# Expert loop of a streaming-encoder block: a fourth item size of 32 rows, and whole-row gathers and scatters

**Trace summary.** One profiled execution on the slowest core, in us unless ns is written; L12 is line 12 of the kernel. 1 busy time (PEld: TensorE's weight loads), 2 busy tenths in 40 slices (PEclk: granted clock), 3 DMA queues, 4 the chain that ended last, 5 costly groups with the idle time before them and its releaser, 6 DMA issues.

```text
span 1515.5 us, 26332 instructions
## 1 busy us (share of the span) xinstructions
PE 1379.8 (91%) x8012; PEld 689.1 (45%) x8013; DVE 505.4 (33%) x1482; ACT 243.5 (16%) x408; POOL 129.0 (9%) x141
## 2 busy tenths in 40 slices
PE   6999999999489999999999899899989989887786
PEld 6997666679323433444443333333333333322222
DVE  5734443433523222222243232322322332223222
ACT  5422555221201000000010000100000000000000
POOL 1000001000011001000010101101011110100001
PEclk9999999999689999999999999999999999988888
DMA  9340032225467669999999999999999999999995
GB/s 308 100 129 29 14 98 87 81 87 222 181 245 291 257 253 399 379 393 351 413 353 415 411 414 403 409 417 409 415 411 411 407 410 415 410 410 413 416 415 187
DMA packets 94048, 464.91 MB, mean 307 GB/s; under 512 B 8488, under 2 KB 32968, under 8 KB 44856
## 3 DMA queue, kind: packets, MB, share of 16 engines
q1 hardware_dynamic: 81440, 434.14, 71.2%
q0 software_dynamic: 11696, 29.65, 7.4%
q10 hardware_dynamic: 872, 0.57, 0.1%
HBM read 449.23 MB, written 15.09 MB: 306 GB/s over the span
## 4 chain that ended last, share of the span: by engine, by line
DMA 42%; PE 26%; issue 2%; DVE 1%; SPq 1%; DVEq 0%; POOL 0%; ACT 0%; POOLq 0%; ACTq 0%
DMA ring<-in_w_gate_up_dram 22%; DMA ring<-in_w_down_dram 20%; PE PJ L1496 16%; PE SBK L1496 8%; PE TT L1549 1%; PE TT L1629 1%; DVE work L1141 0%; SPq L406 0%; SPq L353 0%; DVEq L353 0%; DVE work L1130 0%; SPq L403 0%; DVE work L1170 0%; DVE work L1172 0%; PE TT L1469 0%
## 5 line engine op out<-in xcount | busy, mean ns | idle before, releaser
L1496 PE MATMUL PJ<-ring,work 128*64 128x512 f32 (+2 forms) x3264 | 629.2, 538 | 73.1 <-DMA ring<-in_w_gate_up_dram 54.0
L1496 PEld LDWEIGHTS PJ<-ring,work 128*64 128x64 f32 (+2 forms) x3264 | 207.0, 134 | 423.7 <-issue 338.2
L1496 PE MATMUL SBK<-ring,work 128*64 128x512 f32 (+2 forms) x1632 | 297.3, 522 | 1.4 <-DVE work L1179 1.4
L1496 PEld LDWEIGHTS SBK<-ring,work 128*64 128x64 f32 (+2 forms) x1632 | 105.8, 132 | 188.9 <-issue 174.1
L1141 DVE COPY work<-PJ 128x256 f32<-128x256 f32 (+1 forms) x66 | 29.5, 489 | 288.3 <-PE PJ L1496 288.3
L524 POOL DMA_INDIRECT out_dram<-work,plan_i x42 | 66.2, 1577 | 616.5 <-issue 349.2
L735 ACT ACTIVATE work<-PJ 128x256 f32<-128x256 f32 (+1 forms) x66 | 25.4, 436 | 434.5 <-PE PJ L1496 434.5
L753 ACT ACTIVATE work<-SBK,plan_w 128x512 f32<-128x512 f32 (+2 forms) x42 | 27.7, 681 | 354.0 <-PE SBK L1496 354.0
L509 POOL DMA_INDIRECT work<-h_rows,plan_i x44 | 44.2, 1005 | 381.6 <-issue 208.6
L1284 PE MATMUL PJ<-w_hi,hT_hi 128*128 128x256 f32 x256 | 73.4, 287 | 0.0
L1284 PE MATMUL PJ<-w_lo,hT_hi 128*128 128x256 f32 x256 | 73.1, 286 | 0.0
(11 more groups left out here) (239 smaller groups left out, 1259.7 us busy)
## 6 DMA issues: line engine op xcount, KB each, us to landing
ring<-in_w_gate_up_dram SPq DMA_DIRECT2D x256, 1024.0 KB, 7.7
ring<-in_w_down_dram SPq DMA_DIRECT2D x128, 1024.0 KB, 7.4
raw<-in_w_in_dram SPq DMA_DIRECT2D x18, 1024.0 KB, 8.5
raw<-in_w_out_dram SPq DMA_DIRECT2D x4, 1024.0 KB, 6.6
work<-in_x_dram SPq DMA_DIRECT2D x4, 512.0 KB, 5.2
raw<-in_w_branch_b_dram SPq DMA_DIRECT2D x2, 1024.0 KB, 5.7
work<-rel_rows POOLq DMA_DIRECT2D x8, 256.0 KB, 4.1
raw<-in_w_branch_a_dram SPq DMA_DIRECT2D x2, 1024.0 KB, 5.5
```

What stands on the lines that cost most here:

```text
L1496: ins = mm(dst[j * b:(j + 1) * b, off + col:off + col + n], lhs[:, off + c * P + j_in * b:off + c * P + (j_in + 1) * b], w[:, j * W + col: ...
```

**Old kernel.**

| | us |
|---|---|
| median of 3 executions (lowest, highest) | 1517.74 (1517.22, 1518.24) |
| the profiled execution's own time | 1517.29 |
| its span in the profile | 1515.5 |
| PE busy | 1379.8 (91%) |
| DVE / ACT / POOL busy | 505.4 / 243.5 / 129.0 |
| mean granted TensorE clock | 0.962 |
| chain that ended last: DMA / PE | 42% / 26% |
| hardware queue of the weights: bytes, share of 16 engines | 434.14 MB, 71.2% |
| software queue (gathers, scatters): packets, bytes, share | 11,696, 29.65 MB, 7.4% |

**Task.**

```python
# x: (1, 512, 1024) float32
x = x + merged @ w_out[l]                     # attention and gated-MLP branches, merged
h2 = rms_norm(x, norm2_g[l]).reshape(512, 1024)
# router: logits = h2 @ router_w + router_b; top 4 of 32 experts; softmax over the four
# each expert, for its own tokens:
gate, up = split(xb @ w_gate_up[e] + b_gate_up[e])        # 1024 -> 2 x 1024
act = (clip(up, -7, 7) + 1) * (min(gate, 7) * sigmoid(1.702 * min(gate, 7)))
y = act @ w_down[e] + b_down[e]                           # 1024 -> 1024
out[token] += y * weight                                  # summed over the four experts
```

**Patch.** An item of at most 32 tokens becomes a size of its own, with one block of 32 and one round of turns instead of two; the semaphores that count rounds are raised by two in that one round. Gathers and scatters of every size now move whole rows of 4 KB, one DMA each, onto as many partitions as the size has rows. So PE turns eight slices of `size` rows, the fold is done when DVE reads them from PSUM, and ACT unfolds the results in 128/b copies per block. The plan gets a third set of one-hot rows, one for whole rows beside those for the folded weights.

```diff
-    SIZES = {64: [(64, 0)], 96: [(64, 0), (32, 512)], 128: [(128, 0)]}
-    ROUNDS = {64: [(0, 0, 256), (0, 256, 256)], 96: [(0, 0, 512), (1, 0, 256)], 128: [(0, 0, 512), (0, 512, 512)]}
+    SIZES = {32: [(32, 0)], 64: [(64, 0)], 96: [(64, 0), (32, 512)], 128: [(128, 0)]}
+    ROUNDS = {32: [(0, 0, 256)], 64: [(0, 0, 256), (0, 256, 256)], 96: [(0, 0, 512), (1, 0, 256)], 128: [(0, 0, 512), (0, 512, 512)]}
...
             with eng.If(count < 65):
-                body(64)
+                with eng.If(count < 33):
+                    body(32)
+                with eng.Else():
+                    body(64)
+                eng.nop()
...
+        def per_round(size):
+            return 2 // len(ROUNDS[size])
+        def through_round(item, size, n_):
+            return item * 2 + per_round(size) * (n_ + 1)
...
                 def go(size):                                    # gather
-                    blocks = SIZES[size]
-                    for n_, (b, off) in enumerate(blocks):
-                        nc.gpsimd.indirect_dma_start(
-                            out=xg[:, off:off + D * b // P], out_offset=None, in_=folded(h2_rows, b),
-                            in_offset=bass.IndirectOffsetOnAxis(ap=plan_i[:, n_:n_ + 1], axis=0)) \
-                            .then_inc(gathered, 32 // len(blocks))
+                    nc.gpsimd.indirect_dma_start(
+                        out=xg[0:size, :], out_offset=None, in_=h2_rows[:, :],
+                        in_offset=bass.IndirectOffsetOnAxis(ap=plan_i[0:size, 0:1], axis=0)).then_inc(gathered, 32)
...
+                    nc.gpsimd.indirect_dma_start(                # scatter, also one for each size
+                        out=out_rows[:, :], out_offset=bass.IndirectOffsetOnAxis(ap=plan_i[0:size, 6:7], axis=0),
+                        in_=yrow[0:size, :], in_offset=None, compute_op=ALU.add).then_inc(scattered, 32)
...
                     for n_, (b, off) in enumerate(SIZES[size]):  # ACT, results
-                        w = D * b // P
-                        last = nc.scalar.activation(yrow[:, off:off + w], YD[:, off:off + w], ACT.Copy,
-                                                    scale=plan_w[:, 6 + n_:7 + n_])
+                        w, row = D * b // P, 64 * n_
+                        for j in range(P // b):
+                            own = slice(j * b, (j + 1) * b)
+                            last = nc.scalar.activation(yrow[row:row + b, j * w:(j + 1) * w], YD[own, off:off + w],
+                                                        ACT.Copy, scale=plan_w[own, 6 + n_:7 + n_])
...
-                for n_, (b, _) in enumerate(blocks):             # DVE, plan
+                for n_, of_block in enumerate({32: (whole, of_first_32), 64: (whole, of_64), 96: (whole, of_64, of_32),
+                                               128: (whole,)}[size]):
                     for t in range(T):
                         nc.vector.tensor_scalar(onehot[:, n_, t, :], of_block, pos[:, t, bass.ds(e, 1)], None,
                                                 ALU.is_equal)
...
-                x_, y_ = (a[:, off:off + w].rearrange("p (c j n) -> p c j n", j=J, n=b) for a in (xt, YD))
+                x_ = xt[:, off:off + w].rearrange("p (c j n) -> p c j n", j=J, n=b)
+                y_ = YD.rearrange("p (j c n) -> p c j n", j=J, n=P)[:, :, :, 64 * n_:64 * n_ + b]
...
-                for n_ in range(2):                              # PE, plan
+                for n_ in range(3):
...
-                    for b, off in SIZES[size]:                   # PE, turn_in
-                        for c in range(KD * b // P):
-                            at = slice(off + c * P, off + (c + 1) * P)
-                            last = nc.tensor.transpose(YD[:, at], xg[:, at], ident[:])
+                    for k in range(KD):
+                        last = nc.tensor.transpose(YD[:, k * P:k * P + size], xg[0:size, k * P:(k + 1) * P],
+                                                   ident[0:size, 0:size])
...
-            EARLY = {64: 3, 96: 2, 128: 2}
-            MIDDLE = {64: 4, 96: 4, 128: 3}
+            EARLY = {32: 3, 64: 3, 96: 2, 128: 2}
+            MIDDLE = {32: 4, 64: 4, 96: 4, 128: 3}
```

More of the change, by code:

```diff
@@ L190, in block_kernel @@
         slots_32 = region(8, 640, P)
-        more_64 = region(8, 1536, P)
-        more_32 = region(8, 1664, P)
-        onehot = region(8, 1024, 512).bitcast(BF16).rearrange("p (b t n) -> p b t n", b=2, t=T)
+        slots_first_32 = region(8, 832, P)
+        more_first_32 = region(1, 1024, P)
+        more_64 = region(8, 1792, P)
+        more_32 = region(8, 1920, P)
+        onehot = region(8, 1024, 768).bitcast(BF16).rearrange("p (b t n) -> p b t n", b=3, t=T)
         wTe = region(6, 1024, 512)
@@ L220, in block_kernel @@
         tile_0 = sb("tile_0", [P, T])
-        copy_no = sb("copy_no", [P, 2])
         plan_i = sb("plan_i", [P, 8], I32)
@@ L247, in block_kernel @@
         YD = SBK[:, :, :].rearrange("p b n -> p (b n)")
-        found_at = TT[:, 1008:1008 + 2 * VALS]
+        found_at = TT[:, 1008:1008 + 3 * VALS]
         arrived = [sem(f"arrived{j}") for j in range(SLOTS)]
@@ L323, in by_rows @@
                 eng.nop()
+        def per_round(size):
+            return 2 // len(ROUNDS[size])
+        def through_round(item, size, n_):
+            return item * 2 + per_round(size) * (n_ + 1)
         def turned_at(size, n_):
-            return (512 * n_, 512 * n_ + 256) if size == 64 else (0, 512)
-        def folded(rows_, b):
-            return rows_.rearrange("s (j n) -> (s j) n", j=P // b)
+            return (512 * n_, 512 * n_ + 256) if size <= 64 else (0, 512)
         def each_item(eng, body):
@@ L484, in _ @@
             for table_, base, pattern in ((slots_128, 0, [[1, S]]), (slots_64, 0, [[0, 2], [1, 64]]),
-                                          (slots_32, 64, [[0, 4], [1, 32]])):
+                                          (slots_32, 64, [[0, 4], [1, 32]]), (slots_first_32, 0, [[0, 4], [1, 32]])):
                 link(nc.gpsimd.iota(table_, pattern=pattern, base=base, channel_multiplier=0,
@@ L488, in _ @@
             link(nc.gpsimd.memset(region(8, 1024, 1024), 0.0))
-            for j in range(4):
-                link(nc.gpsimd.memset(copy_no[32 * j:32 * j + 32, 0:1], float(j // 2)))
-                link(nc.gpsimd.memset(copy_no[32 * j:32 * j + 32, 1:2], float(j)))
             link(nc.gpsimd.iota(iota_e, pattern=[[1, E]], base=0, channel_multiplier=0,
@@ L734, in go @@
                             act.wait_ge(up_used, item * KD + KD)
-                        nc.scalar.activation(gs[:, o:o + w], PJ[:, 0, o:o + w], ACT.Copy).then_inc(gs_ready, 1)
+                        nc.scalar.activation(gs[:, o:o + w], PJ[:, 0, o:o + w], ACT.Copy).then_inc(gs_ready, per_round(size))
                 return go
@@ L741, in go @@
                         o = SIZES[size][blk][1] + c0
-                        act.wait_ge(g_ready, item * 2 + (n_ + 1))
-                        nc.scalar.activation(es[:, o:o + w], eg[:, o:o + w], ACT.Sigmoid, scale=ALPHA).then_inc(s_ready, 1)
+                        act.wait_ge(g_ready, through_round(item, size, n_))
+                        nc.scalar.activation(es[:, o:o + w], eg[:, o:o + w], ACT.Sigmoid, scale=ALPHA).then_inc(s_ready, per_round(size))
                 return go
@@ L964, in _ @@
             be = [P, T, E]
-            dve.wait_ge(pool_made, 19)
+            dve.wait_ge(pool_made, 12)
             link(nc.vector.tensor_copy(ones_b[:], ones[:]))
@@ L1031, in _, with plan @@
             dve.wait_ge(counts_there, 1)
-            def plan(e, size, item, base, at, slots=None):
-                blocks = SIZES[size]
-                for n_, (b, _) in enumerate(blocks):
-                    of_block = slots[b] if slots is not None else {128: slots_128[:, 0:P], 64: slots_64, 32: slots_32}[b]
+            def plan(e, size, item, base, at, whole, of_64, of_32, of_first_32):
+                for n_, of_block in enumerate({32: (whole, of_first_32), 64: (whole, of_64), 96: (whole, of_64, of_32),
+                                               128: (whole,)}[size]):
                     for t in range(T):
@@ L1043, in plan @@
                 found = found_at.rearrange("p (b c) -> p b c", c=VALS)
-                nc.vector.tensor_reduce(plan_w[:, 0:2], found[:, :, 2:5], AX_X, ALU.add)
-                nc.vector.tensor_reduce(tok_f[:], found[:, :, 0:2], AX_X, ALU.add).then_inc(dve_chain, 1)
-                dve.wait_ge(dve_chain, base + at + 1)
[L1047 to L1054, removed]
+                if size == P:
+                    nc.vector.tensor_reduce(plan_w[:, 0:1], found[:, 0:1, 2:5], AX_X, ALU.add)
+                else:
+                    nc.vector.tensor_reduce(plan_w[:, 0:2], found[:, 1:3, 2:5], AX_X, ALU.add)
+                nc.vector.tensor_reduce(tok_f[:, 0:1], found[:, 0:1, 0:2], AX_X, ALU.add).then_inc(dve_chain, 1)
+                dve.wait_ge(dve_chain, base + at + 1)
```

(52 more changed lines are left out.)

**Forecast.** PE's chain of waits was taken to bound the expert loop before 800 us, the weight stream from then on. Terms of -20 - 5 + 5 (added transposes and plan products) - 2 = -22 us gave 1496 us, between 1482 and 1517.

**After the run.** The kernel now needs 33.0% more time.

The changed kernel takes 2017.33 us (2009.22 to 2027.19, 4 runs) against 1517.48 us (1515.62 to 1518.24, 4 runs): a ratio of 1.3299, 95% interval 1.3232 to 1.3366. It is 500 us slower, where 22 us faster was forecast.

The account below looks back on a forecast made before the run.

Parts of the forecast that it names:

- the losing side: If hardly any item has at most 32 rows, only the added work stays: about 1523 us; chance of slower 0.11.
- The three PE-bound pairs: Expert loop before 800 us: small items shrink to 32 rows, each pair gains 6.8 us up to the stream's limit; 20 us.
- The first pair: Pair also holding the fullest expert's leftover: loses one small block's 10 us, less what the stream takes back; 5 us gained.
- Whole rows: Later in the expert loop: fewer gathered bytes and whole rows instead of halves and quarters save some 2 us of stream.

Follow-up runs that it names:

- the whole-row part alone: The changed kernel without the size of 32 rows, small items taken as 64, whole-row gathers, turns and unfolding copies kept; 1546.54 us against 1516.31 us.

**Why the prediction was wrong.**

**The main cause.** The change makes PE's loop body longer, from 1200 to 1667 instructions (a float32 matmul counted as four), and at the place where it landed it touches, counted from the start of PE's program, eight pages of 256 instructions (16 KB) instead of five. From then on PE's instructions are fetched anew in each of the 32 rounds of the loop, nine packets of 16 KB an item: 314 instruction packets in the run instead of 28. PE stands still for 438.7 us of "issue" from 500 us on, where it had 11.7; 266 us of them stand directly behind the jump back to the loop's start. Two pairs of runs show it. The changed kernel with its loop moved by 134 never executed instructions ahead of it, so that it touches seven pages, took 1547.35 us with 33 packets instead of 2017.33 us with 314. The kernel before with 472 never executed instructions in the loop took 1523.74 us while they lay in seven pages, and 2101.42 us once 150 more ahead of the loop put them into eight (one run each). That the place of the loop decides is thereby shown. That the line runs between seven and eight pages rests on the count, in which what the runtime puts ahead of PE's program is left out.

The Trainium skill ("Runtime: NRT & Kernel Launch", section "Instruction fetch mechanics") says that PE's instruction memory is 128 KiB, 2048 instructions, and is refilled in blocks of 16 KiB, and that a taken branch to a target outside the window has to fetch its page first. The traces agree with the blocks, 16.4 KB a packet, and with a stall behind a jump, up to 17.4 us here. The same section calls that window two pages; the measurement decides against that for PE, since bodies of seven pages ran round without a fetch. Eight pages are that section's 128 KiB, yet a body that touched eight by this count was fetched anew, so what can be kept here is less than the whole.

**The step that failed.** The prediction put "the added transposes, one-hot rows, wider loop body and second copy of results" together at 6 us above the time before, and the loop body only on the losing side; its sum of -22 us has no term for it. The loop body is a term of its own, and it measured 2017.33 - 1547.35 = 470 us. Nothing in the page before warns of it: five pages fit, and a loop that fits shows no instruction queue. What could have been read ahead is the diff: a fourth body inside every branch of PE's loop, 96 float32 matmuls of 32 columns among them.

**Where those 500 us sit.** Before to after, PE's idle time grew by 400.5 us and its busy time by 103.9 us, together the 504 us of the span. The second part is the clock. Where PE paused in every item, the granted clock of the stretches fell from 0.98 to 0.86, a mix of its levels 2.4 and 1.2 GHz, and one multiplication by gate and up went from 616 to 717 ns on average. It is a follower of the first: right behind a stop of 17.45 us the clock granted from 666 to 673 us was 0.57, and in 673 to 690 us, without a stop, it was 1.00. With the loop moved, the mean clock is at 0.947 again, and the same matmuls keep PE busy for 1367.4 us instead of 1483.7.

**The three PE-bound pairs, 20 us forecast.** From 640 to 790 us a 128-row and a small item follow each other at PE's pace, and each such pair was to fall from 70.1 to 63.3 us. They gave nothing. I had estimated four or five items of at most 32 rows and set one into each pair. The traces hold three (3456 records of multiplications by gate and up instead of 3264, and 192 are three times 64), all three worked through before 610 us (three multiplications by down in 32 columns with 64 records, at 504.86, 568.39 and 601.31 us with the loop moved); the small items of the bounded pairs have 33 to 64 rows. With the loop moved those pairs still follow at 70.4 us. Their bound was read rightly, the tokens of their items were guessed.

**The first pair, 5 us forecast.** A small block less was to save 10 us of PE, of which the stream takes half back. From the first full item's main multiplication to the next one's it takes 97.4 us with the whole-row part alone and 92.0 us with the size of 32 beside it: 5.4 us. That this meets the 5 us is in part luck, since two items of at most 32 rows lie in that stretch (down at 568.39 and 601.31 us) where the forecast counted one. In the chain of waits an item of 32 rows is multiplied by down in 3.59 us and one of 64 in 7.02 us, so a small block costs about half, as forecast. But between 480 and 620 us, where PE enters the longer loop, it also stands in "issue" for 19.6 us where the whole-row part alone has 0.9 (that the loop's length does this is likely, not shown), and in all the changed kernel with the loop moved (1547.35 us) is no faster than the whole-row part alone (1546.54 us).

**Whole rows, 2 us gained in the forecast.** They cost 30 us: without the size of 32 the kernel took 1546.54 us against 1516.31 us. The forecast took the time on the stream as bytes over a constant rate; the bytes stayed (29.64 against 29.65 MB) and the rate sank from 410 and more to between 398 and 403 GB/s, for the 700 us in which the stream is the bound. That is some 21 of the 30 us. The other 8.6 us are lost before 750 us, 5.9 of them before the first full item's main multiplication (511.55 against 505.70 us). Which piece of the whole-row part slows the stream, and which delays the start of the loop, is open.

**The side the time fell on.** It had a chance of 0.11, priced at 1523 us. The cost of the whole-row part alone would have put it outside the range.

**What to carry to other kernels.**

Before adding a variant to a loop with branches, count the instructions of its body on each engine, dead variants too, and where it starts: here bodies of some 1670 instructions on PE (6.5 pages of 256) were 470 and 578 us slower or faster for a shift by 134 and 150 instructions. In a profile, look for the instruction queue inside a loop; where it has packets per round and PE's waits end in "issue" behind the jump back, look at the code before the work: less code in the loop, or another place for it, gave the time back here. And when a gain hangs on how the data fall (how many items, in which pairs), say so as a condition, not as a term.

**What the runs showed of the hardware.**

- Counted from the start of PE's program, PE ran round in bodies of 1667 and 1672 instructions in seven pages with 33 and 30 instruction packets in the whole run; in eight pages the same bodies drew 314 and 312, about nine a round. No kernel here came out between the two. Bodies that touch more than eight pages weren't tried.
- Code that is only jumped over counts too: 116 matmuls in the loop and 37 ahead of it, none of which ever ran, brought the kernel before from 1517.3 to 2101.4 us.
- The nine packets of a round are 147 KB in some 50 us, 1.3% of the DMA engines, and yet PE stands still for 438.7/32 = 13.7 us a round: what costs is the waiting for them, not the bandwidth they take.
- With gathers and scatters of 4 KB rows on 64 to 128 partitions the whole DMA stream ran 2 to 3% slower than with folded ones of 1 to 4 KB on 128 partitions, though they have a quarter fewer packets. That kernel also has the turns, copies and one-hot rows that whole rows need; the two were not told apart.
